# Three token tiles side by side at the start of a gated projection, with the weights landed in eight pieces

**Profiler page.** How to read it: one execution, slowest core, us unless ns; L and a number is a source line. 1 busy time by engine, 2 the same in 40 slices (tenths; PEclk the granted TensorE clock), 3 DMA queues, 4 the chain that set the end, 5 groups by cost and what they waited for, 6 DMA issues and landing times.

```text
span 2527.3 us, 39151 instructions; the slowest of 8 cores (2518.7 to 2527.3 us)
## 1 busy us (share of the span) xinstructions
PE 2434.8 (96%) x13480; PEld 1168.1 (46%) x13480; DVE 1371.8 (54%) x1719; ACT 1191.4 (47%) x1715; POOL 301.6 (12%) x483
## 2 busy tenths in 40 slices
PE   5999999999999999999979999899999999999998
PEld 3555555555544444444434444444444444444443
DVE  2432333444324747466644444769989898842222
ACT  2422222333326666657542222568887788721111
POOL 4442321000010000000013333010000000000000
PEclk9999999999999999999979999999999999999999
DMA  8452545111143222222255554282322222275662
GB/s 193 134 74 20 75 83 107 55 34 34 34 84 58 42 47 41 43 45 41 43 128 161 168 160 114 83 136 60 66 55 56 55 64 58 72 229 164 200 195 105
DMA packets 276545, 228.52 MB, mean 90 GB/s; under 512 B 173696, under 2 KB 237696, under 8 KB 274560
## 3 DMA queue, kind: packets, MB, share of 16 engines
q1 hardware_dynamic: 227568, 181.43, 25.0%
q0 software_dynamic: 48784, 44.58, 13.4%
HBM read 188.73 MB, written 81.79 MB: 107 GB/s over the span
## 4 chain that ended last, share of the span: by engine, by line
PE 91%; DMA 3%; DVE 2%; ACT 2%; issue 2%; POOL 0%; SPq 0%; DVEq 0%; ACTq 0%; POOLq 0%
PE ps L32 52%; PE ps L856 13%; PE ps L1043 12%; PE ps L730 4%; PE ps L882 2%; DMA act_scr<-t_ab 1%; PE ps L791 1%; PE ps L909 1%; PE ps L904 1%; DMA t_xt<-x 1%; PE ps L914 1%; PE ps L747 1%; PE ps L761 1%; PE ps L715 1%; PE ps L918 1%
## 5 line engine op out<-in xcount | busy, mean ns | idle before, releaser
L32 PE MATMUL ps<-t_uT,t_wua 128*128 128x512 bf16 x1408 | 321.1, 381 | 5.1 <-ACT t_ca L1237 3.6
L32 PE MATMUL ps<-t_uT,t_wuv 128*128 128x512 bf16 x1408 | 318.2, 379 | 0.0
L1043 PE MATMUL ps<-t_wd,t_actt 128*128 128x512 bf16 x1400 | 303.6, 379 | 0.3 <-issue 0.3
L1538 DVE SCALAR_TENSOR_TENSOR t_cv<-t_uv,t_vecs,t_cv 128x1024 f32<-128x1024 bf16 (+2 forms) x176 | 226.8, 1289 | 41.0 <-ACT t_cv L1237 22.7
L1538 DVE SCALAR_TENSOR_TENSOR t_ca<-t_ua,t_vecs,t_ca 128x1024 f32<-128x1024 bf16 (+2 forms) x176 | 226.7, 1288 | 14.2 <-ACT t_ca L1237 2.1
L1182 ACT ACTIVATE t_pT<-ps 128x1024 bf16<-128x1024 f32 x170 | 173.8, 1022 | 101.2 <-PE ps L882 101.0
L32 PEld LDWEIGHTS ps<-t_uT,t_wua 128*128 128x128 bf16 x1408 | 138.3, 98 | 173.3 <-issue 9.5
L32 PEld LDWEIGHTS ps<-t_uT,t_wuv 128*128 128x128 bf16 x1408 | 137.8, 98 | 166.1
L1043 PEld LDWEIGHTS ps<-t_wd,t_actt 128*128 128x128 bf16 x1400 | 136.9, 98 | 165.7 <-issue 0.8
L1448 DVE TENSOR_TENSOR t_pT<-t_pT,t_E 128x1024 bf16<-128x1024 bf16 x170 | 117.4, 691 | 130.4 <-ACT t_pT L1182 128.7
L856 PE MATMUL ps<-t_uT,t_wq 128*128 128x512 bf16 x768 | 186.9, 387 | 0.4
(11 more groups left out here) (149 smaller groups left out, 3653.8 us busy)
## 6 DMA issues: line engine op xcount, KB each, us to landing
t_actt<-act_scr SPq DMA_DIRECT2D x14, 1408.0 KB, 13.4
t_xt<-x SPq DMA_DIRECT2D x32, 512.0 KB, 4.2
t_x<-x SPq DMA_DIRECT2D x32, 512.0 KB, 4.8
h_scr<-t_hT SPq DMA_DIRECT2D x32, 512.0 KB, 5.7
t_ht<-h_scr SPq DMA_DIRECT2D x32, 512.0 KB, 4.1
out<-t_ot SPq DMA_DIRECT2D x32, 512.0 KB, 3.0
v_scr<-t_vt SPq DMA_DIRECT2D x96, 128.0 KB, 2.6
act_scr<-t_ab SPq DMA_DIRECT2D x22, 448.0 KB, 3.2
```

What stands on the lines that cost most here:

```text
L32: ins = e.matmul(out, lhsT=lhsT, rhs=rhs, start=(i == 0), stop=(i == n - 1))
L1043: ins = e.matmul(bank(hb_ + half), lhsT=lhsT, rhs=wd[:, kc, half * 512:(half + 1) * 512], start=(kc == 0), stop=(kc == 21))
L1538: e.scalar_tensor_tensor(out=v, in0=u_view(u, b + side, nb, off, w), scalar=vcol(V_FW + row * 3 + k), in1=v, op0=ALU.mult, op1=ALU.add).th ...
```

**Old kernel.**

| | us |
|---|---|
| median of 3 runs | 2528.79 |
| lowest, highest of them | 2527.2, 2671.26 |
| the profiled execution's own time | 2528.91 |
| its span on the slowest core | 2527.3 |
| spans of the eight cores | 2518.7 to 2527.3 |

**Reference program.**

```python
def rms_norm(x, g):
    xf = x.astype(jnp.float32)
    y = xf * lax.rsqrt(jnp.mean(xf * xf, axis=-1, keepdims=True) + RMS_EPS)
    return (y * g.astype(jnp.float32)).astype(x.dtype)

u = rms_norm(h, norm_mix_g[l])
proj = u @ w_in[l]
conv_a, conv_gate, q, k, v, gate_logits = jnp.split(proj, split_idx, axis=-1)
z = conv_a * jax.nn.sigmoid(conv_gate)
z = depthwise_conv(z, conv_dw_w[l], conv_dw_b[l])
...
```

**Patch.** The first half of the gated weights is requested in eight pieces of one chunk each, each with a semaphore of its own, in place of two pieces of four chunks. TensorE first transposes tiles 0 to 2, then goes through the chunks as they land, and multiplies each with all three tiles (banks 0, 1 and 6 for `a`; 2, 3 and 7 for `g`); the transposes of tiles 3 and 4 stand behind the chunks 6 and 7. From tile 5 the order is as before. The requests of the fourth and fifth x tiles (i = 3 and 4) wait for weight pieces 3 and 4. On ScalarE, `gate(i-4)` now stands ahead of `square(i)`, in the whole loop.

```diff
+        def a_bank(n):
+            return 6 if n == 2 else A_[n % 2]
+
+        def g_bank(n):
+            return 7 if n == 2 else G_[n % 2]
...
-        w0_in, w1_in, wv_in, wvc_in = sem_list("w0_in", 2), sem("w1_in"), sem("wv_in"), sem("wvc_in")
+        w0_in, w1_in, wv_in, wvc_in = sem_list("w0_in", 8), sem("w1_in"), sem("wv_in"), sem("wvc_in")
...
@@ sync
                     if i >= 4:
                         e.wait_ge(xs_p, i - 3)
                         e.wait_ge(sq_a, i - 3)
+                    if i in (3, 4):
+                        e.wait_ge(w0_in[i], 16)
                     load_x(i)
@@ gpsimd
-                for q in range(2):
-                    e.dma_start(out=w01[0][:, 4 * q:4 * q + 4], in_=w_ag_d[0, :, 4 * q:4 * q + 4]).then_inc(w0_in[q], 16)
+                for kc in range(8):
+                    e.dma_start(out=w01[0][:, kc], in_=w_ag_d[0, :, kc]).then_inc(w0_in[kc], 16)
@@ tensor
                     for kc in range(8):
-                        if n == 0 and kc % 4 == 0:
-                            e.wait_ge(w0_in[kc // 4], 16)
                         ins = e.matmul(bank(A_[n % 2]), lhsT=uT[:, kc, rsl], rhs=w01[hf][:, kc, 0:512], start=(kc == 0),
                                        stop=(kc == 7))
...
-                for i in range(34):
+                for i in range(3):
+                    norm_tr(i)
+                e.wait_ge(uT_v, 3)
+
+                for kc in range(8):
+                    e.wait_ge(w0_in[kc], 16)
+                    for r in range(3):
+                        rsl = slice(r * 128, (r + 1) * 128)
+                        ins = e.matmul(bank(a_bank(r)), lhsT=uT[:, kc, rsl], rhs=w01[0][:, kc, 0:512], start=(kc == 0),
+                                       stop=(kc == 7))
+                        if kc == 7:
+                            ins.then_inc(a_t, 1)
+                        ins = e.matmul(bank(g_bank(r)), lhsT=uT[:, kc, rsl], rhs=w01[0][:, kc, 512:1024],
+                                       start=(kc == 0), stop=(kc == 7))
+                        if kc == 7:
+                            ins.then_inc(g_t, 1)
+                    if kc >= 6:
+                        norm_tr(kc - 3)
+                for i in range(5, 34):
                     if i < 32:
                         norm_tr(i)
-                    if i >= 2:
-                        glu(0, i - 2)
+                    glu(0, i - 2)
@@ scalar
-                    e.activation(out=sg[n % 2][:], in_=bank(G_[n % 2]), func=AF.Sigmoid).then_inc(sg_a, 1)
+                    e.activation(out=sg[n % 2][:], in_=bank(g_bank(n)), func=AF.Sigmoid).then_inc(sg_a, 1)
...
                 for i in range(36):
+                    if i >= 4:
+                        gate(i - 4)
                     if i < 32:
                         square(i)
-                    if i >= 4:
-                        gate(i - 4)
@@ vector
-                                    in0=cap(ps[:, A_[n % 2] * 512: A_[n % 2] * 512 + 1], [[4, 128], [1, 4]]),
+                                    in0=cap(ps[:, a_bank(n) * 512: a_bank(n) * 512 + 1], [[4, 128], [1, 4]]),
```

**Forecast.** The prediction took TensorE to bound the kernel where the change acts, so waits there add to the end. From 2528.8 us, 4 off at the front and 9.1 added in the steady loop gave 2533.8 us, range 2528 to 2540.

**After the run.** The edit cost 0.57% of the run time.

| | before | after |
|---|---|---|
| median, us (8 executions of each, side by side) | 2528.16 | 2542.92 |
| the profiled execution's span, slowest core | 2527.3 | 2540.8 |
| spans of the eight cores | 2518.7 to 2527.3 | 2533.6 to 2540.8 |

The ratio is 1.0057, 95% interval 1.0046 to 1.0069, that is 14.4 us more (0.0057 x 2528.16). The change made the kernel slower; the prediction had 2533.8 us with a range up to 2540. Executions in which the granted clock of some cores fell take longer, with either kernel, so the ratios go by the others while the medians are of all, and of the four experiments in which it fell every time only the first 185 us of the traces are read.

A forecast was written before the change was run, and what follows sets the result against it.

The forecast's parts named there:

- the sign: Whole kernel: predicted slightly slower, 2533.8 us; faster by over 2% 0.01, within 2% 0.98, slower by over 2% 0.01.
- The new order makes the steady loop slower, by 9.1 us: Steady loop: gate ahead of square makes two tiles take 8.5 us in place of 7.8, +9.1 us over 26 tiles.
- The front saves 4 to 5 us: Kernel start: tile four ends near 41.9 us, 5 us earlier than before; 4 counted, allowing for part of the clock's risk.
- the first gate at 31 us: End of the three-tile block: ScalarE's first gate can start at about 31 us, after the matmuls or last weight piece.
- the fourth tile 7.3 us later: After the block: two tiles' chains and a product come first, so the fourth tile starts some 7.3 us after the first gate.
- The third x tile's square: Kernel start: with eight short weight pieces the third x tile was expected at about 12 us; its square had started at 24.38.
- the low clock: After the block: up to 3.4 us of the 5 us front saving goes if the clock is then low.
- The 48 matmuls of the block take about 13 us: Three-tile block: 48 matmuls start near 18 us, some 14 at 0.43 us, the rest at 0.216, about 13 us.
- Short pieces bring the x tiles earlier: Kernel start: eight short weight pieces in place of two of 2 MB bring the third x tile at about 12 us.
- The sum of the forecast, -4 + 9.1: Whole kernel: 2528.8 us less 4 at the front plus 9.1 in the steady loop gives about 2533.8 us.

**Why the prediction had the sign right and the size wrong.**

**The main cause** of the 14.4 us is ScalarE's new order, the gate (the sigmoid of a tile's second bank) of tile i-4 ahead of the square (which starts the norm) of tile i. With this swap alone the old kernel took 2541.43 us against 2527.76 (ratio 1.0048, interval 1.0033 to 1.0063: 12.1 us by the ratio); with the swap alone undone, the changed kernel took 2527.38 against 2527.76 (0.9997, 0.9985 to 1.0008). The square needs nothing but the x tile, which has long landed. Behind the gate it also waits for the matmuls of the tile four earlier, and with it wait the mean, the scaling, the transposes and two tiles later the matmuls again. In the old order the square of tile i stood behind the gate of tile i-5, whose matmuls end 3.90 us sooner, and that was enough: the scaled rows of tile 7 were ready at 47.37 us and TensorE took them at 50.70. The new order closes a ring of 8.62 us for two tiles, while TensorE has 7.80 us of work for them: every second tile it waits. ScalarE was 38% busy in that stage (7.58 of the 20 us from 60 us on), GpSimd 43% (8.51); what counted was the order and the length of the ring, not the load. In the Trainium skill, Perfetto Trace Analysis, section "Tensor Engine Instruction (MATMUL, LD_WEIGHTS)", it says that VectorE, ScalarE and GpSimd execute strictly first in, first out. The trace agrees: the square at 51.29 us starts only behind the gate at 50.79, though its x tile had landed by 33.0 us and ScalarE had been idle for 10.31 us before.

Step by step:

- *The new order makes the steady loop slower, by 9.1 us.* Right in mechanism, 1.9 us short. The forecast added 4.3 us from the end of the gate's matmuls to the end of the scaled rows, 0.13 us to the transposes and 4.07 us to the next end: 8.5 us. The first and last terms held (4.31 and 4.06); the hand-over to the transposes took 0.25 us. So a round of two tiles took 0.82 us more than before, not 0.7. From the fifth tile on, 25 tiles took 108.45 us where they had taken 97.50: 10.95 us more, of which thirteen such rounds make 10.7.
- *The front saves 4 to 5 us.* This is the step that failed: at the fifth tile the changed kernel is 3.7 us behind, where the forecast had it 5 us ahead. It had the first gate at 31 us, the fourth tile 7.3 us later, at 38.3; it came at 45.54. Three terms were wrong. The third x tile's square started at 16.71 us, not 12, a figure for which the forecast had no row, and so the first gate came at 35.80, 4.8 us later than forecast, about where the kernel before has its first gate (35.36), though then with the matmuls of three tiles done. The way from there to the fourth tile took 9.74 us, not 7.3, mainly as GpSimd issues four weight requests (2.20 us) between its work on the fifth and the sixth tile, both of which TensorE must transpose ahead of the fourth tile's matmuls; that they stand there is seen in the code, and they were left out. With the requests moved ahead, the fourth tile's matmuls came 1.9 us earlier. And the low clock, held to be a risk of up to 3.4 us, was there: granted 0.50 from about 41.7 to 48.5 us, the fourth tile 1.5 us longer. The three make 4.8 + 2.4 + 1.5 = 8.7 us. With the swap undone and the rest of the change kept, the fifth tile began at 44.5 us (median of the cores), against 46.6 before and 50.3 with the whole change: 5.8 us at this mark hang on the order, and what is left of the front's saving is 2 us, not 5.
- *The 48 matmuls of the block take about 13 us.* Right: 13.2 us, from 23.23 to 36.4 us, but 5 us later than forecast.
- *Short pieces bring the x tiles earlier.* Right in sign (third tile 24.38 to 16.71 us), half a truth in what it is worth: with the eight pieces as the only change the last weight piece was awaited until 36.64 us, and the second half of the channels began 6.4 us later than before. It is a trade between two loads. In the first 12 us the weights' queue carried 0.86 MB before and 0.50 MB after; the x queue 1.02 and 1.44 MB. The packets say why: between 7 and 12 us, while both queues had work, the weights' queue carried 66 packets and the x queue 70 before the change, 200 and 192 after it. Each time the two took equal turns, and a weight packet was 8.2 KB as written before and 1.8 KB after. The Trainium skill says in DMA: Bandwidth & Descriptors, section "Queues, rings and completion order", that an engine takes turns between its queues a packet at a time. By these counts the trace agrees.

The block and the order also act on each other. With the old order the block, the pieces and the later x requests save 1.9 us by the start of the second half of the channels; with the new order they add another 2 us to the 12.6 that the order alone costs there (medians of the eight cores, one trace of each kernel). The trace shows where: with the new order no tile past the fourth is in work while the block runs, the first square behind it starts at 36.29 us, and TensorE waits 3.64 and 3.92 us; with the old order one wait of 3.20 us is left. The saving of the other parts is not shown in the whole time, and the later x requests were not tried alone.

The sum of the forecast, -4 + 9.1, should have been +3.7 + 10.95 = 14.65 by the marks of the trace. Of this miss of 9.6 us (the 4 us in the sum had set 1 us aside for the clock), 7.7 lie in the front and 1.9 in the loop.

**What to carry to other kernels.**

On an engine that works in order, put the work that starts the next tile's chain (it needs only data that has landed) ahead of the work that waits for the matmuls, also where the engine is idle most of the time; check such a swap by adding up the ring once around, from the end of the matmuls to the same engine's next start, with each hand-over, and compare it with the bounding engine's work in that ring. A block that merges the first tiles should have the next tiles' chain done while it runs, or its saving goes into the restart: here waits of 3.64 and 3.92 us, and the lower clock from the second one on. When a load is cut into smaller pieces, look at what it shares the DMA engines with, since the share changes both ways.

**What had not been expected of the hardware.**

The same weights in pieces of one quarter of the run length took a smaller share beside the x tiles: requested as early and with nothing else changed, 1.67 of their 2.10 MB had moved by 26 us and the last piece was awaited until 36.64 us, where in two long pieces the whole load had landed by 24 us (requested at 1.6 and 2.3 us, the slower of the two landing 21.7 us after its request). And the granted clock fell to 0.50 near 41.7 us, when TensorE had done nothing since the end of the block but one tile's transposes (0.61 us at 40.21), and stayed there until about 48.5 us, although the matmuls had begun again at 45.54.
